# Eight gate blocks as single units between the score stages of an encoder step, SiLU by the exponential, six weight buffers

## The chip, the cores and the metric

The kernel runs on all 8 cores of one Trainium2 chip. The metric is device time in microseconds (us) of the slowest core; less is better. Engines: PE (TensorE, matmul), DVE (VectorE), ACT (ScalarE), POOL (GpSimd) and SP, whose queue issues the transfers. All data are 32-bit floats.

## The reference, cut to what matters

One layer of a streaming encoder, for 1024 prompt rows and 8 x 16 sample rows:

```
h = rms_norm(x);  [qa|ka|va|za|qb|kb|vb|zb] = h @ w_in
oA = sliding-window attention with sinks (8 heads, window 128)
oB = differential attention (4 heads, two softmax maps each), per-head rms_norm
mix = concat(oA * silu(za), oB * silu(zb)) @ w_out
x   = x + rms_norm(mix)
y   = x + sigmoid(x @ w_gate) * rms_norm(p @ w_ple)
```

Sample rows also attend to caches of 1024 (B) and 128 (A) older rows. Keys and values of the new rows are outputs too.

## The kernel before, in words

Each core owns 128 prompt rows and one sample batch of 16 rows: 144 columns ("own"). It computes keys and values of all 1040 rows itself. Features lie on partitions, rows along the free axis. The program of each engine is written out by hand, with semaphores; every engine works through its list in order.

**Big blocks on PE.** For each of the four B heads, a key block (`k0` to `k3`) and a value block (`v0` to `v3`) are projected for all 1040 rows in three matmul passes (`head_block`, lines 511 to 513), into one of two large PSUM tiles, `wide0` and `wide1`. The score matrices of a head (`scores`, line 589) use the same two tiles: `s20` and `s21` are the two maps of head 2. `WIDE` is the list of who uses which tile in which order; PE waits until the user before has been read out (`wide.free`). DVE reads the scores out (`bias`, line 1216: add the bias, take the minimum), and the values (`take_values`, lines 1192 and 1194).

**Small work on PE.** Transposes of probabilities (`turn`), of values (`turn_v`, with `turn_own` for the sample rows), the products with values (`average`), and for the sample rows `turn_sample`, `average_sample` (products with the cached values `vc0` to `vc3`) and `finish_sample`. They use two small PSUM banks, in the order of the list `BANKS`; ACT copies most results out.

**Gates.** z is projected for the 144 own columns only, in eight weight blocks `za0` to `za3` (window heads) and `zb0` to `zb3`, all behind the last value block `v3`, each 16 matmul records (line 537), into the wide tiles. ACT computes the sigmoid, POOL and DVE multiply.

**Tail.** ACT squares the four outputs and the picked sample output (`squares_of_rows`), DVE makes the per-head norm (`sub_norm`), PE turns the result (`turn_normed`), DVE multiplies with gate and gain into `merged` (lines 1412, 1416), PE merges with `w_out` (blocks `out0` to `out7`, line 756), sums squares (`add_squares`, line 737), and projects the layer embedding (`embed(i)`, line 728, four pairs of eight matmuls). DVE computes the norm of mix in a chain of small operations (lines 164 to 179), then `h`; then come the gate blocks (lines 768, 779) and the output.

**Transfers.** Weights and the B caches pass through `SLOTS` buffers of 512 KB in the order of `BLOCKS`; SP issues a block when the block `SLOTS` places before has been used (`wait_released`), in order, with stores and the load of the tail's data (`load_tail`: `w_ple`, `pT`, own columns of x, possible only when `v3` is projected, because it overwrites x) at set places between.

Of the kernel before, what the change touches and what calls it, by code (L numbers as in the profile page):

```python
# [81 lines left out]
BANKS = [(name, i % 2, 1, taken) for i, (name, taken) in enumerate(  # L82
# [103 lines left out]
def encoder_step(nc, xT, pT, w_in, w_out, w_gate, w_ple, gains, lam_in, sinks_a, sinks_s, consts, strip, band,  # L186
                 sample_b, sample_a, pick, is_map, kb_cache, vb_cache, ka_cache, va_cache,
                 yT, kT_out, vT_out, rolled_k, rolled_v):
    with ExitStack() as ctx:
# [32 lines left out]
        x_g = mk.sb("x_gained", [P, KT, NOWN])  # L222
        rms = mk.sb("rms", [P, TOK])
# [54 lines left out]
        turned_s = early[:, ROW_S:2 * ROW_S].rearrange("p (k c) -> p k c", c=P)  # L278
        bias_sb, bias_sa = early[:, 4096:4096 + TOK], early[:, 4096 + TOK:4096 + TOK + WIN + DSEQ]
# [145 lines left out]
        def _(sp):  # L425
# [36 lines left out]
            for dst, src in ((lam, lam_in), (sink_a, sinks_a), (sink_s, sinks_s), (band_sb, band), (map_sb, is_map),  # L462
# [4 lines left out]
                "kc1": lambda: (load_biases(), store_head(0), store_near()),  # L467
                "zb0": lambda: store_head(1), "vc2": lambda: store_head(2), "za0": lambda: store_head(3),
                "out5": lambda: load_tail(),
# [38 lines left out]
        def _(pe):  # L508
# [169 lines left out]
            def average_sample(caches):  # L678
                row = 2 * DSEQ
                if caches[0] == 0:  # L680
                    for source in ("tsa", "tsb", "tsc", "va"):
                        bank.out(pe, source)
                    bank.free(pe, "os")
                out_b, out_a = bank.at("os")[:, 0:P], bank.at("os")[:, P:2 * P]
                for i in caches:
                    wait_block(pe, f"vc{i}")
                    values = w_raw[slot_of(f"vc{i}")][:].rearrange("p (t c) -> p t c", t=2)
                    for t in range(2):
                        for n in range(BH):
                            rows = slice(n * row, (n + 1) * row)  # L690
                            last = pe.matmul(out_b[rows], turned_s[:, 2 * i + t, rows], values[:, t, n * P:(n + 1) * P],
                                             start=(i == 0 and t == 0), stop=False)
                    last.then_inc(block_used, 1)
                if caches[-1] < 3:
                    return
# [7 lines left out]
            def finish_sample():  # L703
# [3 lines left out]
                pe.matmul(bank.at("post")[0:BH * DSEQ, 0:P], pick_sb[:], o_b[:], start=True, stop=True)  # L707
# [33 lines left out]
            def merge_part(j, parts):  # L741
# [4 lines left out]
                if j == 6:  # L746
                    wide.out(pe, "za")
# [821 lines left out]
```

## Time and profile before

| | |
|---|---|
| median of 3 runs | 235.42 us (235.3 to 235.56) |
| profiled execution, own time | 235.63 us |
| its span on core 2, the slowest, which the profile shows | 233.8 us (cores 230.7 to 233.8) |
| busy, share of the span | PE 92%, DVE 44%, ACT 35%, POOL 26% |
| mean granted TensorE clock of core 2 | 0.982 |

A profiled execution lasts 1.8 us longer than the span of its slowest core; the median of the three runs is 0.2 us below it. Busy PE time counts overlapping matmuls up to their modelled ends, so short waits hide in it; waits are read from the timeline.

### The profile page before, as it was taken

Reading aid. Unit: us, or ns where it says so; the run is one execution under the profiler, and the core shown is the slowest. Engines: PE = TensorE matmul, PEld = TensorE weight load, DVE = VectorE, ACT = ScalarE, POOL = GpSimd, SP = SyncE. Lnnn points to the kernel's source line nnn. Section 1 sums busy time; section 2 is a strip of 40 time slices with the busy share of each in tenths; the row PEclk is TensorE's granted clock in tenths of the full one; section 3 lists DMA queues with packets and bytes.
Section 4 is the critical chain, followed back from the end, with each engine's and each line's share of the span. In section 5 each row is a group of like instructions: output and inputs, shape, how many; then the busy total and the mean of one; then the engine's idle time right before and its main releaser. Section 6 shows DMA issues by size and latency. Waiting matters only on the chain.

```text
span 233.8 us, 3810 instructions; the slowest of 8 cores (230.7 to 233.8 us)
## 1 busy us (share of the span) xinstructions
PE 215.0 (92%) x1572; PEld 200.3 (86%) x1572; DVE 102.2 (44%) x193; ACT 81.2 (35%) x153; POOL 61.9 (26%) x49
## 2 busy tenths in 40 slices
PE   8299999999799999899999799599999999798993
PEld 2299998999599889598998599499999999697993
DVE  0278995998390404422203640502201542129841
ACT  4469865106151051742300532133241631021310
POOL 2425710849080048470210080000000021102040
PEclk9769999999999999999999999999999999999999
DMA  5997999885494000330020913000058999992211
GB/s 108 233 363 192 279 296 269 235 271 189 128 311 114 3 1 0 90 118 0 3 90 8 278 78 102 13 3 0 0 188 274 278 324 297 331 345 100 93 50 50
DMA packets 14577, 35.65 MB, mean 152 GB/s; under 512 B 2768, under 2 KB 6736, under 8 KB 14432
## 3 DMA queue, kind: packets, MB, share of 16 engines
q1 hardware_dynamic: 14560, 35.41, 49.3%
q8 instruction: 12, 0.20, 0.3%
q14 instruction: 5, 0.04, 0.1%
HBM read 34.08 MB, written 1.44 MB: 152 GB/s over the span
## 4 chain that ended last, share of the span: by engine, by line
PE 79%; DMA 8%; DVE 6%; ACT 3%; issue 1%; POOL 1%; SPq 1%; DVEq 0%
PE wide L511 15%; PE wide L512 14%; PE wide L513 14%; PE wide L537 14%; DMA w_raw<-w_out 6%; PE wide L779 5%; PE bank L610 3%; DMA x_first<-xT 3%; PE wide L589 3%; PE wide L768 2%; PE wide L756 2%; DVE prob L1216 2%; PE bank L601 1%; PE bank L568 1%; POOL w_lo L1092 1%
## 5 line engine op out<-in xcount | busy, mean ns | idle before, releaser
L511 PE MATMUL wide<-x_hi,w_hi 128*128 128x384 f32 (+1 forms) x208 | 69.0, 332 | 9.4 <-DVE nmax L1216 4.1
L512 PE MATMUL wide<-x_lo,w_hi 128*128 128x384 f32 (+1 forms) x208 | 67.0, 322 | 0.0
L513 PE MATMUL wide<-x_hi,w_lo 128*128 128x384 f32 (+1 forms) x208 | 66.9, 322 | 0.0
L511 PEld LDWEIGHTS wide<-x_hi,w_hi 128*128 128x128 f32 x208 | 39.8, 191 | 13.4 <-issue 11.2
L512 PEld LDWEIGHTS wide<-x_lo,w_hi 128*128 128x128 f32 x208 | 39.8, 191 | 0.0
L513 PEld LDWEIGHTS wide<-x_hi,w_lo 128*128 128x128 f32 x208 | 39.6, 191 | 0.0
L537 PE MATMUL wide<-x_gained,w_raw 128*128 128x144 f32 x256 | 33.0, 287 | 0.0
L537 PEld LDWEIGHTS wide<-x_gained,w_raw 128*128 128x128 f32 x256 | 32.1, 190 | 0.5 <-issue 0.2
L1092 POOL TENSOR_TENSOR w_lo<-w_raw,w_hi 128x1024 fp32r<-128x1024 f32 x8 | 19.1, 2383 | 32.3 <-ACT w_hi L874 32.1
L756 PE MATMUL wide<-tail,w_raw 128*128 128x144 f32 x128 | 16.1, 287 | 1.6 <-DMA w_raw<-w_out 1.6
L756 PEld LDWEIGHTS wide<-tail,w_raw 128*128 128x128 f32 x128 | 15.8, 190 | 1.8 <-issue 1.8
L1151 POOL TENSOR_TENSOR tail<-tail 128x576 f32<-128x576 f32 x1 | 1.7, 1692 | 47.1 <-ACT tail L964 47.1
L1106 POOL TENSOR_SCALAR strip_sb<-strip_sb 128x1024 f32<-128x1024 f32 x3 | 8.3, 2775 | 16.5 <-DVE nmax L1216 16.5
L1192 DVE TENSOR_TENSOR k_near<-wide,rms 128x272 f32<-128x272 f32 x3 | 1.3, 442 | 25.8 <-PE wide L513 25.8
L874 ACT ACTIVATE w_hi<-w_raw 128x1024 fp32r<-128x1024 f32 x8 | 8.3, 1052 | 11.3 <-DMA w_raw<-w_in 10.4
L779 PE MATMUL wide<-tail,w_raw 128*128 128x144 f32 x96 | 11.9, 286 | 0.0
L779 PEld LDWEIGHTS wide<-tail,w_raw 128*128 128x128 f32 x96 | 11.8, 190 | 0.0
L1304 DVE TENSOR_SCALAR tail<-wide,gain 128x144 f32<-128x144 f32 x16 | 4.9, 360 | 14.5 <-ACT tail L957 14.5
L1167 DVE SCALAR_TENSOR_TENSOR x_lo<-x_first,gain,x_hi 128x1040 fp32r<-128x1040 f32 (+2 forms) x5 | 7.7, 1530 | 6.6 <-ACT x_hi L983 3.8
L908 ACT ACTIVATE prob<-prob,nmax 128x1024 f32<-128x1024 f32 x8 | 9.1, 1140 | 1.4 <-DVE nmax L1216 1.4
L1216 DVE CUSTOM_DVE_ANT_0 prob<-wide,strip_sb 128x1024 f32<-128x1024 f32 x8 | 9.5, 1222 | 0.0
L924 ACT ACTIVATE o<-bank,inv 128x128 f32<-128x128 f32 x4 | 1.5, 367 | 22.3 <-PE bank L610 22.3
(201 smaller groups left out, 291.7 us busy)
## 6 DMA issues: line engine op xcount, KB each, us to landing
w_raw<-w_in SPq DMA_DIRECT2D x24, 512.0 KB, 6.8
w_raw<-w_out SPq DMA_DIRECT2D x8, 512.0 KB, 7.4
w_raw<-w_gate SPq DMA_DIRECT2D x8, 512.0 KB, 10.2
w_raw<-kb_cache SPq DMA_DIRECT2D x4, 512.0 KB, 6.4
w_raw<-vb_cache SPq DMA_DIRECT2D x4, 512.0 KB, 4.3
x_first<-xT SPq DMA_DIRECT2D x3, 520.0 KB, 6.8
early<-xT SPq DMA_DIRECT2D x2, 520.0 KB, 12.2
tail<-w_ple SPq DMA_DIRECT2D x1, 1024.0 KB, 8.4
```

Source lines behind the costliest of these rows:

```text
L511: pe.matmul(out, hi, x_hi[:, k, columns], start=start, stop=False)
L512: pe.matmul(out, hi, x_lo[:, k, columns], start=False, stop=False)
L513: return pe.matmul(out, lo, x_hi[:, k, columns], start=False, stop=stop)
L537: last = pe.matmul(out, block(b)[:, k, :], moving[:, k, :], start=(k == 0), stop=(k == parts - 1))
L756: last = pe.matmul(in_pair(unit, j), block(f"out{j}")[:, k, :], merged[:, k, :], start=(k == first), stop=(k == end))
L779: last = pe.matmul(in_pair(unit, j), block(f"gate{j}")[:, k, :], h[:, k, :], start=(k == 0), stop=(k == KT - 1))
L874: act.activation(w_hi[SPLIT[b] % 2][:], block(b), ACT.Copy).then_inc(w_hi_done, 1)
L908: act.activation(prob_b[:, m, :], prob_b[:, m, :], ACT.Exp, scale=-1.0, bias=nmax[:, n, m:m + 1], accum_out=norm[:, n, m:m + 1]).then_inc( ...
L1092: pool.tensor_tensor(w_lo[s % 2][:], block(b), w_hi[s % 2][:].bitcast(F32), ALU.subtract).then_inc(w_lo_done, 1)
L1106: pool.tensor_scalar(strip_sb[:], strip_sb[:], 0.25, None, ALU.mult).then_inc(strip_ready, 1)
L1167: return dve.scalar_tensor_tensor(out=x_lo[:, k, part], in0=x_raw[k % NX][:, part], scalar=g_pre[:, k:k + 1], in1=x_hi[:, k, part].bitcast ...
L1216: dve.tensor_tensor_reduce(prob_b[:, m, :], flat(wide.at(f"s{n}{m}"))[:, 0:SEQ], strip_sb[:], 1.0, HIGHEST, ALU.add, ALU.min, nmax[:, n, m ...
```

## The change: what it does

- The eight z blocks become single units in the small banks (`gate_block`): `za0` ahead of `scores(0)`, `za1` ahead of `k1`, `za2` behind `v1`, `za3` between `scores(2)` and `v2`, `zb0` between `v2` and `scores(3)`, `zb1` behind `scores(3)`, `zb2` and `zb3` behind `v3`. DVE takes each out (`take_gate`).
- SiLU is z / (1 + exp(-z)): ACT takes the exponential (`exp_gates`, with the table that is loaded anyway), DVE adds 1, inverts and multiplies (`silu`), in three portions of 4, 2 and 2 blocks. Loads of the sigmoid and square-root tables ahead of the merge fall away. The POOL multiply of z falls away.
- The products with the cached values (`average_caches`) stand ahead of `v3`; the new rows' part (`average_own`) gets a bank of its own behind `zb3` and DVE adds it.
- `turn_sample` moves inside `v2`.
- The merge starts with the window half of `out0` and `out2`; `embed(0)` and `embed(1)` stand between that and `turn_normed`; `embed(2)` and `embed(3)` stay in the tail.
- Six weight buffers instead of seven; z lies in memory of its own. `load_tail` follows `out3` instead of `out5` in SP's list.

The core of the diff:

```diff
-SLOTS = 7
+SLOTS = 6
...
+            def gate_block(name):
+
+                bank.free(pe, name)
+                own_block(name, bank.at(name)[:, 0:NOWN], x_g)
...
+            gate_block("za0")
             scores(0)
             turn_own(0)
             turn_va()
+            gate_block("za1")
             head_block("k1", {5: [lambda: turn(0)], 7: [lambda: average(0)]})
...
             scores(2)
-            head_block("v2", {5: [lambda: turn(2)], 7: [lambda: turn_sample([0])]})
-            turn_sample([1, 2])
+            gate_block("za3")
+            head_block("v2", {2: [lambda: turn_sample([0])], 3: [lambda: turn_sample([1])], 4: [lambda: turn_sample([2])],
+                              6: [lambda: turn(2)]})
+            gate_block("zb0")
             scores(3)
-            head_block("v3", {1: [lambda: turn_v(2)], 3: [lambda: turn_own(2)], 5: [lambda: average(2)], 6: [lambda: turn(3)]})
...
+            gate_block("zb1")
+            average_caches()
+            head_block("v3", {2: [lambda: turn_sample_window()], 3: [lambda: turn_v(2)], 4: [lambda: turn_own(2)],
+                              6: [lambda: average(2)], 7: [lambda: turn(3)]})
+            gate_block("zb2")
+            turn_v(3)
+            turn_own(3)
+            gate_block("zb3")
+            average_own()
+            average(3)
+            pick_sample()
+
+            wide.out(pe, "s31")
+            merge_part(0, range(AG))
+            merge_part(2, range(AG))
+            embed(0)
+            embed(1)
+            turn_normed()
...
+            def exp_gates(units, first):
+
+                for unit in units:
+                    bank.out(act, unit)
+                these = slice(first, first + len(units))
+                act.activation(z_exp[:, these, :], z[:, these, :], ACT.Exp, scale=-1.0).then_inc(z_exp_done, 1)
...
             copy_v(3)
+            exp_gates(["zb2", "zb3"], AG + 2)
+            fetch_table(2, ACT.Sqrt)
+            act.wait_ge(terms, 5)
+            for n in range(3):
+                squares_of_rows(n)
             take(3)
...
+            def silu(n, first, count):
+
+                these = slice(first, first + count)
+                dve.wait_ge(z_exp_done, n)
+                dve.tensor_scalar(z_exp[:, these, :], z_exp[:, these, :], 1.0, None, ALU.add).then_inc(z_plus_one, 1)
+                dve.wait_ge(z_plus_one, n)
+                dve.reciprocal(z_exp[:, these, :], z_exp[:, these, :]).then_inc(z_inverse, 1)
+                dve.wait_ge(z_inverse, n)
+                dve.tensor_tensor(z[:, these, :], z[:, these, :], z_exp[:, these, :], ALU.mult).then_inc(silu_ready, 1)
```

On PE, around the scores of head 3, before the change (L675 turns sample probabilities, L589 is `scores(3)`, L511 the first matmul of `v3`):

```order
L675 MATMUL bank<-consts_sb,early 128x128 x7
L589 MATMUL wide<-k_near,qb 128x256 x2
L589 MATMUL wide<-k_far,qb 128x256 x2
L589 MATMUL wide<-k_far,qb 128x512 x2
L511 MATMUL wide<-x_hi,w_hi 128x272
```

The same place with the change (L511 is the last matmul of `v2`, L535 are `zb0` and `zb1`, L592 `scores(3)`, L693 the cached values, L696 and L697 the window's share, L509 the start of `v3`):

```order
L511 MATMUL wide<-x_hi,w_lo 128x384
L535 MATMUL bank<-x_gained,w_raw 128x144 x8
L592 MATMUL wide<-k_near,qb 128x256 x2
L592 MATMUL wide<-k_far,qb 128x256 x2
L592 MATMUL wide<-k_far,qb 128x512 x2
L535 MATMUL bank<-x_gained,w_raw 128x144 x8
L693 MATMUL bank<-w_raw,early 32x128 x32
L696 MATMUL bank<-va_c,early 128x128
L697 MATMUL bank<-own_a,early 128x128
L509 MATMUL wide<-x_hi,w_hi 128x272
```

Two gate blocks and the 32 cache products have moved between work whose PSUM tile DVE has to read out first.

On PE, from the sample's own rows to the merge, before (L699 own rows, L537 z blocks, L707 the pick, L715 and L718 `turn_normed`, L756 the merge):

```order
L699 MATMUL bank<-own_b,early 32x128 x4
L700 MATMUL bank<-va_c,early 128x128
L701 MATMUL bank<-own_a,early 128x128
L537 MATMUL wide<-x_gained,w_raw 128x144 x8
L707 MATMUL bank<-o_b,pick_sb 64x128
L708 MATMUL bank<-consts_sb,o_a 128x128
L537 MATMUL wide<-x_gained,w_raw 128x144 x16
L715 MATMUL bank<-consts_sb,tail 128x128 x4
L718 MATMUL bank<-consts_sb,tail 128x64
L537 MATMUL wide<-x_gained,w_raw 128x144 x8
L756 MATMUL wide<-tail,w_raw 128x144 x64
```

The same with the change, from `zb2` (L571 is `turn_v(3)` with `turn_own(3)`, L706 own rows, L613 `average(3)`, L720 the pick, L765 the merge, L740 the embeds, L727 and L730 `turn_normed`):

```order
L535 MATMUL bank<-x_gained,w_raw 128x144 x8
L571 MATMUL bank<-consts_sb,vT 128x128 x9
L535 MATMUL bank<-x_gained,w_raw 128x144 x8
L706 MATMUL bank<-own_b,early 32x128 x4
L613 MATMUL bank<-v_tok,turned 128x128 x8
L720 MATMUL bank<-o_b,pick_sb 64x128
L765 MATMUL wide<-z,w_raw 128x144 x8
L740 MATMUL wide<-tail 128x144 x8
L727 MATMUL bank<-consts_sb,tail 128x128 x4
L730 MATMUL bank<-consts_sb,tail 128x64
L765 MATMUL wide<-z,w_raw 128x144 x56
```

Behind the pick there stood 32 matmuls of z blocks and the transposes; now there stand two merge halves, two embeds and the transposes.

On ACT, from the copies of the last values to the norm's root, before (L896 and L902 copies of values, L924 the output of head 3, L952 squares, L1056 to L1058 the sample's results):

```order
L896 ACTIVATE v_tok<-bank 128x4x128 x2
L902 ACTIVATE own_b<-bank 16x128
L924 ACTIVATE o<-bank,inv 128x128
L952 ACTIVATE tail,ssq<-o 128x128 x4
L968 ACT_TABLE_LOAD
L968 ACTIVATE idle<-warm 128x1
L1056 ACTIVATE o<-bank 64x128
L1058 ACTIVATE oa<-bank 64x4x16 x2
L952 ACTIVATE tail,ssq<-o 64x128
L168 ACTIVATE sub_root<-sub_mean 128x5
```

The same with the change (L991 is the exponential of `zb2` and `zb3`, L975 squares, L947 the output of head 3, L1092 the sample's):

```order
L919 ACTIVATE v_tok<-bank 128x4x128 x2
L925 ACTIVATE own_b<-bank 16x128
L991 ACTIVATE early<-z 128x288
L995 ACT_TABLE_LOAD
L995 ACTIVATE idle<-warm 128x1
L975 ACTIVATE tail,ssq<-o 128x128 x3
L947 ACTIVATE o<-bank,inv 128x128
L975 ACTIVATE tail,ssq<-o 128x128
L1092 ACTIVATE o<-bank 64x128
L975 ACTIVATE tail,ssq<-o 64x128
L167 ACTIVATE sub_root<-sub_mean 128x5
```

The table load and three squares have moved behind the last gate block.

## Rows read from the trace of the kernel before

**Rows 1.** Merge stage: stretch, busy PE PEld DVE ACT POOL, PEclk, DMA share, GB/s.

```profile
190.70:207.30 16.60, 16.10 (x132) 15.91 (x131) 3.45 (x10) 3.16 (x6) 1.59 (x2) 1.00 0.97 323
```

**Rows 2.** PE timeline: start, us, line, operation, count, idle before and its releaser.

```profile
62.22 0.70 PE L589 MATMUL wide<-k_near,qb 64*128 64x256 f32 x4 [1.00 <-DVE qa L1186]
...
65.77 0.36 PE L511 MATMUL wide<-x_hi,w_hi 128*128 128x272 f32 x1 [0.97 <-DVE nmax L1216]
...
96.90 0.70 PE L589 MATMUL wide<-k_near,qb 64*128 64x256 f32 x4 [0.53 <-DVE vT L1194]
...
134.44 0.36 PE L511 MATMUL wide<-x_hi,w_hi 128*128 128x272 f32 x1 [1.56 <-DVE nmax L1216]
...
149.00 0.70 PE L589 MATMUL wide<-k_near,qb 64*128 64x256 f32 x4 [0.82 <-DVE vT L1194]
...
152.54 0.36 PE L511 MATMUL wide<-x_hi,w_hi 128*128 128x272 f32 x1 [1.55 <-DVE nmax L1216]
```

**Rows 3.** PE timeline from `v3`'s end to the merge.

```profile
167.67 2.12 PE L537 MATMUL wide<-x_gained,w_raw 128*128 128x144 f32 x16
169.63 1.04 PE L568 MATMUL bank<-consts_sb,vT 128*128 128x128 f32 x8
...
172.57 1.95 PE L610 MATMUL bank<-v_tok,turned 128*128 128x128 f32 x16
...
190.66 11.96 PE L756 MATMUL wide<-tail,w_raw 128*128 128x144 f32 x96
203.13 4.16 PE L756 MATMUL wide<-tail,w_raw 128*128 128x144 f32 x32 [0.50 <-DMA w_raw<-w_out]
```

**Rows 4.** ACT timeline behind `v3`.

```profile
170.26 1.09 ACT L896 ACTIVATE v_tok<-bank 128x512 f32<-128x512 f32 x2 [4.61 <-PE bank L568]
...
174.82 0.30 ACT L952 ACTIVATE tail<-o 128x128 f32<-128x128 f32 x1
...
176.11 1.28 ACT L968 ACT_TABLE_LOAD   x1
...
184.14 0.27 ACT L1056 ACTIVATE o<-bank 64x128 f32<-64x128 f32 x1 [6.54 <-PE bank L708]
184.32 0.45 ACT L1058 ACTIVATE oa<-bank 64x64 f32<-64x64 f32 x2
```

**Rows 5.** DVE timeline, the per-head norm and the merge's input.

```profile
185.23 0.17 DVE L164 TENSOR_SCALAR sub_mean<-ssq 128x5 f32<-128x5 f32 x1 [2.33 <-ACT tail L952]
...
187.11 0.27 DVE L1406 TENSOR_SCALAR tail<-o,sub_rstd 64x128 f32<-64x128 f32 x1
...
189.54 0.75 DVE L1412 SCALAR_TENSOR_TENSOR tail<-bank,gain_sub,tail 128x512 f32<-128x512 f32 x1 [1.29 <-POOL tail L1151]
190.20 0.28 DVE L1416 SCALAR_TENSOR_TENSOR tail<-bank,gain_sub,tail 128x64 f32<-128x64 f32 x1
```

**Rows 6.** Timeline of all engines, the norm of mix.

```profile
209.98 1.05 DVE L172 RECIPROCAL tail<-tail 128x144 f32<-128x144 f32 x1 [0.39 <-ACT tail L168]
...
210.75 0.79 POOL L1157 TENSOR_TENSOR tail<-tail 128x288 f32<-128x288 f32 x1 [6.80 <-ACT tail L957]
211.07 0.64 DVE L174 SCALAR_TENSOR_TENSOR tail<-tail 128x144 f32<-128x144 f32 x1
...
211.74 0.94 DVE L177 TENSOR_TENSOR tail<-tail 128x144 f32<-128x144 f32 x1
...
212.72 0.31 DVE L179 SCALAR_TENSOR_TENSOR tail<-tail 128x144 f32<-128x144 f32 x1
```

**Rows 7.** DVE timeline, taking out `v2`.

```profile
147.54 0.44 DVE L1192 TENSOR_TENSOR vT<-wide,rms 128x272 f32<-128x272 f32 x1 [9.05 <-PE wide L513]
```

**Rows 8.** Transfers: queue, count, size of one, median us from issue to landing.

```profile
tail<-xT SPq DMA_DIRECT2D x1, 576.0 KB, 11.6
```

**Rows 9.** The same for blocks issued between 54 and 58 us.

```profile
w_raw<-w_in SPq DMA_DIRECT2D x2, 512.0 KB, 4.1
```

**Rows 10.** All transfers into the weight buffers.

```profile
DMA to landing us min/median/max: 2.7/7.0/12.1
```

More of the change, by code:

```diff
@@ L62 @@
 HEAD = 2
-SLOTS = 7
+SLOTS = 6
 SPLIT = {"k0": 0, "v0": 1, "ka": 2, "va": 3, "k1": 4, "v1": 5, "k2": 6, "k3": 7, "v2": 8, "v3": 9}
 BLOCKS = (["k0", "v0"] + [f"qb{h}" for h in range(BH)] + ["ka", "va"] + [f"qa{g}" for g in range(AG)]
-          + ["k1", "v1", "k2", "k3", "v2"] + [f"kc{i}" for i in range(4)] + ["v3", "zb0", "zb1", "vc0", "vc1"]
-          + ["zb2", "zb3", "vc2", "vc3"] + [f"za{g}" for g in range(AG)]
+          + ["k1", "v1", "za0", "za1", "k2", "k3", "za2", "v2"] + [f"kc{i}" for i in range(4)]
+          + ["v3", "za3", "zb0", "zb1"] + [f"vc{i}" for i in range(4)] + ["zb2", "zb3"]
           + [f"out{j}" for j in range(KT)] + [f"gate{j}" for j in range(KT)])
@@ L466, in _ @@
             after = {
-                "kc1": lambda: (load_biases(), store_head(0), store_near()),
-                "zb0": lambda: store_head(1), "vc2": lambda: store_head(2), "za0": lambda: store_head(3),
-                "out5": lambda: load_tail(),
+                "za2": lambda: (load_biases(), store_head(0), store_near()),
+                "v3": lambda: store_head(1), "vc3": lambda: store_head(2), "out3": lambda: (load_tail(), store_head(3)),
             }
@@ L676, in turn_sample, with average_caches @@
                     last.then_inc(bank.full(unit), 1)
-            def average_sample(caches):
+            def average_caches():
                 row = 2 * DSEQ
[L680 to L683, printed above, removed]
+                for source in ("tsa", "tsb", "tsc", "va"):
+                    bank.out(pe, source)
+                bank.free(pe, "os")
                 out_b, out_a = bank.at("os")[:, 0:P], bank.at("os")[:, P:2 * P]
-                for i in caches:
+                for i in range(4):
                     wait_block(pe, f"vc{i}")
@@ L743, in merge_part @@
                 unit = f"mix{j // 2}"
-                if j % 2 == 0 and parts[-1] == KT - 1:
+                if j % 2 == 0 and parts[0] == 0:
                     pair.free(pe, unit)
-                if j == 6:
-                    wide.out(pe, "za")
                 wait_block(pe, f"out{j}")
@@ L950, in squares_of_rows @@
                 rows = slice(0, P) if n < BH else slice(0, BH * DSEQ)
-                bank.out(act, f"o{n}" if n < BH else "post")
+                bank.out(act, f"o{n}" if n < BH else "picked")
                 act.activation(normed[rows, n, :], o[rows, n, :], ACT.Square,
@@ L1037, in _ @@
             high("v3")
-            clear(2)
+            exp_gates([f"za{g}" for g in range(AG)], 0)
             for i, unit in enumerate(("tsa", "tsb", "tsc")):
@@ L1043, in _ @@
                                ACT.Copy).then_inc(bank.taken(unit), 1)
+            clear(2)
+            exponent(3)
+            exp_gates(["zb0", "zb1"], AG)
+            bank.ready(act, "post")
+            for m in range(2):
+                act.activation(oa[rows_of(m), :, P:NOWN],
+                               bank.at("post")[rows_of(m), m * HD:(m + 1) * HD].rearrange("p (g t) -> p g t", g=AG),
+                               ACT.Copy).then_inc(bank.taken("post"), 1)
             copy_v(2)
-            exponent(3)
             take(2)
@@ L1364, in _ @@
             take_queries(qa, "qa", "qa")
+            take_gate("za0", 0)
             dve.wait_ge(terms, 5)
@@ L1377, in _ @@
             take_values(1)
+            take_gate("za2", 2)
             bias(1)
@@ L1384, in _ @@
             bias(2)
+            take_gate("za3", 3)
             divide_sample()
             weigh(2)
+            silu(1, 0, AG)
             take_values(2)
+            take_gate("zb0", AG)
             bias(3)
-            weigh(3)
-            take_values(3)
+            take_gate("zb1", AG + 1)
             bank.ready(dve, "os")
@@ L1395, in _ @@
             dve.tensor_scalar(o_a[:], bank.at("os")[:, P:2 * P], inv_s[:, 1:2], None, ALU.mult).then_inc(bank.taken("os"), 1)
-            take_z("zb", 4)
+            weigh(3)
+            silu(2, AG, 2)
+            for unit in ("oa0", "oa1", "post"):
+                bank.out(dve, unit)
+            dve.wait_ge(silu_ready, 1)
+            dve.tensor_tensor(z[:, 0:AG, :], z[:, 0:AG, :], oa[:], ALU.mult).then_inc(merged_a, 1)
+            take_values(3)
+            take_gate("zb2", AG + 2)
+            take_gate("zb3", AG + 3)
+            bank.ready(dve, "own")
+            dve.scalar_tensor_tensor(out=o_b[:], in0=bank.at("own")[:, 0:P], scalar=coef_s[:, 0:1], in1=o_b[:],
+                                     op0=ALU.mult, op1=ALU.add).then_inc(bank.taken("own"), 1)
+            silu(3, AG + 2, 2)
             dve.wait_ge(ssq_ready, BH + 1)
```

130 lines of the change are left out of this document (48 added, 82 removed), and 12 rows, old and new, of tables (BANKS, WIDE).

## The prediction, made before the result was known

> **What bounds the kernel now.** I read the timeline of PE first, for its idle times, then those of the other engines at these places, then the transfers. PE is busy nearly everywhere, so the time is PE's work plus its waits. Between 61 and 153 us six waits have one pattern [rows 2]: a score stage or the block behind it needs a wide PSUM tile that DVE is still reading out (1.00, 0.97, 0.53, 1.56, 0.82 and 1.55 us). From the end of `v3` at 167.67 to the merge at 190.66 PE never waits, since eight z blocks lie there [rows 3]. In the merge the transfers run at 0.97 of their time [rows 1], and PE waits once, 0.50 us, for a block of `w_out` [rows 3]. Behind it comes a chain of small DVE operations that PE's next large work needs [rows 6].
>
> **The change, part by part.**
>
> *Six z blocks as fillers.* A block takes 1.96 us (167.67 to 169.63) [rows 3], more than any of the six waits, and needs only loaded weights and a small bank. `za0` and `za1` lie on the waits of 1.00 and 0.97, `za2` on 0.53, `za3` on 1.56, `zb0` on 0.82, `zb1` with the cached values on 1.55. Their work is not new, only moved, so all 6.43 us is won if three things hold. *Weights:* with six buffers `za0` is issued when `qa0` has been used and needed after `qa1`, a `turn_v`, `qa2` and `qa3`, 3 x 1.96 + 0.9 = 6.8 us later; blocks issued in that stretch land in 4.1 [rows 9]; the median of all is 7.0 and the longest 12.1 [rows 10], so 0 to 5.3 us late. I take 0, since no transfer queues there. All other fillers have over 8 us. *Banks:* each filler's bank has been emptied before it starts, by my replay of `BANKS`. *DVE:* the first `silu`, ahead of `take_values(2)`, costs an add and a multiply of 576 columns, at most 0.8 each (0.75 for 512 [rows 5]), and a reciprocal of at most four times 1.05, the price of 144 columns [rows 6]: 5.8 us. DVE idled 9.05 us there [rows 7], and its cover grows with `v2`. Without cover it would push `scores(3)` and all behind it. The second portion is half as long and lies in `v3`. Value: 6.43.
>
> *Weights in the merge.* `out0` to `out3` now replace the cached values, used before `v3`, so they land 20 us before the merge; `out6` and `out7` have 8.8 us each (rival 2). The wait of 0.50 goes.
>
> *POOL beside the norm of mix.* Two DVE operations took 0.64 and 0.94 us where one of that size takes 0.31; the first ended at 211.71, just behind a POOL add that ran from 210.75 to 211.54 [rows 6]; a second add followed at once. These adds sum squares of the embeds. With `embed(0)` and `embed(1)` done early, the first add comes in the merge and the second at the squares of `embed(2)`, some 1.5 us earlier than now, beside DVE's first step out of PSUM and the start of the reciprocal. Won: 0.33 + 0.63 = 0.96; at worst nothing. The reciprocal of before ran 0.28 us into a POOL add and POOL's add kept its 0.79, so these two don't hold each other up here [rows 6]. The Trainium skill's page "SBUF — State Buffer", section "Who interferes with whom", says that DVE and POOL share a pair of ports as an exclusive lock, and that a DVE instruction with one SBUF input outside the two-port modes doesn't take it. By that rule the sum stands; by a lock for every DVE instruction the reciprocal would start at the add's end, under 0.1 us later.
>
> *`turn_own(3)` right behind `turn_v(3)`.* Before, a z block stood between them. Both, and `zb3` behind, now wait for ACT to empty the two banks: ACT's copies end at 171.35, 1.72 after the transposes began at 169.63 [rows 3, 4]; with 0.15 for the hand-over `zb3` can start 1.87 after, where PE has 1.0 of work. New wait: 0.9.
>
> *The end of the attention.* Call the end of `zb3` zero. DVE takes it out by 0.35 (0.3 and a hand-over), ACT takes the exponential by 0.8, loads the table (1.28) and idles through its dummy: 2.25. Three squares at 0.30: 3.15. The output of head 3 (ready at 0.5 + 1.9 = 2.4) and its square: 3.7. The sample's copy and square take 184.14 to 185.23 without the two `oa` copies of 0.45 [rows 4, 5]: 4.4. DVE's last SiLU portion (at most 0.5 + 2.1 + 0.5) ends by 4.0, ahead of that. The norm takes 185.23 to 187.38, 2.15 [rows 5]: 6.55; hand-over and transposes 0.75: 7.3; the two products 0.94 (189.54 to 190.48) [rows 5] and a hand-over: 8.4. Then the rest of the merge can start. PE has in these 8.4 us: own rows 0.2, average 1.8, pick 0.35, two merge halves and two embeds of eight matmuls (0.98 each, half a z block) 3.9, transposes 0.65: 6.9. New waits: 1.5. Before, the z blocks `za2` and `za3` covered this chain. ACT is what sets it: table load and squares stood under z blocks before.
>
> *Two embeds ahead of the merge.* They are PE work on the path now, 2 x 0.98 = 1.96. Before, `embed(0)` stood between two sums of squares, where `embed(2)` stands now, and `embed(1)` beside DVE's norm of mix, where it was free. They fill what would else be wait, so 1.5 + 1.96 is what DVE's and ACT's chain costs.
>
> *The rest.* Two table loads on ACT and POOL's product fall away beside other work: 0; without that cover each load would give 1.28 back. Pick, window transposes, cache products and merge halves are moved at equal size.
>
> *Sum.* Won 6.43 + 0.50 + 0.96 = 7.89; lost 0.9 + 1.5 + 1.96 = 4.36; net 3.5. The profiled execution took 235.63 us (span 233.8 and 1.8 around it): 232.1. The median of the runs shown lies 0.2 below that one: **231.9**, 1.5% less. 0.2% (0.47 us) is about what a measurement of this kernel can tell from no change.
>
> **The rivals.**
>
> 1. *The tail's data come late.* `load_tail` can't start before `v3` ends, and `embed(0)` is now needed 1.96 + 1.87 + 1.96 + 4.6 = 10.4 us behind that (before, some 40). Its third transfer, the own columns of x, is issued about 1.0 later and took 11.6 [rows 8]: 12.6, late by 2.2, and 0.1 of it was idle anyway: 234.0. Against it: those 11.6 were spent behind queued `w_out` blocks, at 0.97 busy [rows 1]; now the queue is empty and blocks of nearly the size land in 4.1 [rows 9]. The Trainium skill, "DMA: Bandwidth & Descriptors", "Why small descriptors are slow (HBM only)", gives about 3 cycles of overhead per packet on trn2; for pieces of 576 B, 18 beats of 32 B, that is an estimated sixth more. By that rule alone this transfer wouldn't be late. Chance 0.15.
> 2. *Slower: six buffers starve the merge.* `out6` is issued when `out0` has been used and needed after `out1`, a half and three blocks: 4.5 x 1.96 = 8.8 us. At the longest landing of 12.1 [rows 10] it is 3.3 late, and the 3.5 are gone; from 12.3 on the change costs time; at 14 it is 5.2 late: 237.1. For it: the merge is where transfers are busiest. Against it: four `w_out` blocks are out of that queue, and the median is 7.0. Chance 0.07.
> 3. *The fillers don't fill.* If each filler's own hand-overs (weights, bank, reading out) cost half a microsecond, 3.0 of 6.43 goes back: 234.9, no change. Nothing in the replay asks for it. Chance 0.06.
> 4. *The chain behind `zb3` is shorter than I price it*, since ACT and PE overlap more, or merge and embeds leave no gap: the 2.4 of new waits shrink to 0.7: 230.2. Chance 0.12.
>
> **How the numbers follow.** The forecast has 0.60, with a range of its own from 231.0 to 232.9 (0.5 on each of the new waits, the POOL term at nothing). With rivals 1 and 4 the range is 230.2 to 234.1. Faster: 0.60 + 0.15 + 0.12 = 0.87; within 0.2%: rival 3, rounded, 0.05; slower: rival 2, rounded, 0.08.
>
> **What would show it.** Right: no idle of PE at the first matmul of `k1`, `v2`, `v3` and of `scores(0)`, `scores(1)`, `scores(3)`; `v3` ending some 8 us later (176) and the merge's rest starting near 190.5, as before; two gaps on PE around `turn_normed` near 0.1 and 1.1, one of 0.9 ahead of `zb3`; L173 and L176 of the new file near 0.31. The step behind `zb3` is wrong if ACT's squares end elsewhere than 4.4 after it. A wait of `embed(0)` for the tail's transfer shows rival 1; one of the merge for `w_out`, rival 2. I am wrong if the fillers' waits return on the banks, or if the chain behind `zb3` is off by over a microsecond.

## The result, and the profile after

The changed kernel took 232.17 us (median of four runs, 231.24 to 232.86) beside 235.49 for the kernel before on the same chip: a ratio of 0.986, with an interval of 0.983 to 0.990. The forecast was 231.9, with a range of 230.2 to 234.1. In the first of the three sets of runs below (mean granted clock 0.91 to 0.95 on every core) and in many executions of the third the clock was lower for long stretches, the kernel before's too, so a time there stands only beside the time of before in its own set, and a ratio leaves out the executions that stand out as slow.

The profiled execution took 232.44 us (span 230.6 on core 6, one of the two slowest). PE's waits on that core, without three of its start-up, in us in total, times and longest:

```profile
...
PE wide L777 <- DVE tail L1471: 1.8, 1, 1.8
PE wide L765 <- DVE z L1450: 1.0, 1, 1.0
...
PE wide L740 <- DMA tail<-xT: 0.7, 1, 0.7
PE wide L509 <- DVE nmax L1240: 0.6, 1, 0.6
PE wide L509 <- DVE k_far L1218: 0.4, 1, 0.4
PE bank L535 <- ACT v_tok L919: 0.3, 1, 0.3
```

All six waits of [rows 2] are gone, and so is the one for `w_out` of [rows 3]. (At the places of the two L509 PE waited 0.5 and 0.4 in the kernel before as well, the first time for POOL.) Three entries are new: L765, the rest of the merge, for DVE's last product; L740, `embed(0)`, for the own columns of x; L535, `zb3`, for ACT. One has grown, from 0.34: L777, the first gate blocks, for `h`. The timeline of PE from the end of `v3` on, the same core (start, time, instructions, idle ahead of them):

```profile
173.78 2.12 PE L535 MATMUL bank<-x_gained,w_raw 128*128 128x144 f32 x16
175.74 1.61 PE L571 MATMUL bank<-consts_sb,vT 128*128 128x128 f32 x9
177.64 2.23 PE L535 MATMUL bank<-x_gained,w_raw 128*128 128x144 f32 x16 [0.29 <-ACT v_tok L919]
179.80 0.43 PE L706 MATMUL bank<-own_b,early 128*32 128x128 f32 x8
...
185.57 2.23 PE L740 MATMUL wide<-tail 128*128 128x144 f32 x16 [0.67 <-DMA tail<-xT]
187.64 0.60 PE L727 MATMUL bank<-consts_sb,tail 128*128 128x128 f32 x4
...
189.45 13.96 PE L765 MATMUL wide<-z,w_raw 128*128 128x144 f32 x112 [1.00 <-DVE z L1450]
203.24 0.65 PE L749 MATMUL bank<-tail,consts_sb 128*128 128x144 f32 x4
...
209.38 5.83 PE L777 MATMUL wide<-tail,w_raw 128*128 128x144 f32 x32 [1.78 <-DVE tail L1471]
215.05 1.14 PE L788 MATMUL wide<-tail,w_raw 128*128 128x144 f32 x8
```

`zb2`, the transposes of v, `zb3`, the own rows; then the embeds, the transposes of the normed rows (L727), the rest of the merge, the sums of squares, the gate blocks. Read the last two rows: `gate0` and `gate2` take 5.67 us from start to start. The same rows of core 2:

```profile
209.18 4.16 PE L777 MATMUL wide<-tail,w_raw 128*128 128x144 f32 x32 [1.78 <-DVE tail L1471]
213.17 3.10 PE L788 MATMUL wide<-tail,w_raw 128*128 128x144 f32 x24
```

Here they take 3.99, as on all cores before. The stretches of core 6 tell why (length, busy time of PE, its weight loads, DVE, ACT, POOL; then the granted clock, the DMA share and GB/s):

```profile
208.20:209.20 1.00, 0.00 (x0) 0.00 (x0) 0.88 (x3) 0.00 (x0) 0.00 (x0) 1.00 0.00 0
210.00:210.60 0.60, 0.60 (x4) 0.60 (x4) 0.54 (x2) 0.00 (x0) 0.00 (x0) 0.50 0.00 0
213.00:214.00 1.00, 1.00 (x11) 1.00 (x10) 0.61 (x3) 0.60 (x2) 0.00 (x0) 1.00 0.00 0
```

PE stood idle for 1.78 us; then the granted clock is 0.50, the lower level of 1.2 GHz, and 1.00, the level of 2.4 GHz, again by 213. Six of the eight cores show this (all but 2 and 7), none of before. It costs 5.67 - 3.99 = 1.68 us. In before PE idled 0.34 us at this place (core 2):

```profile
214.23 4.16 PE L768 MATMUL wide<-tail,w_raw 128*128 128x144 f32 x32 [0.34 <-DVE tail L1438]
```

The work of ACT and DVE behind `zb3`, which ended at 179.80 (core 6): DVE's mean (L163) is the answer to [rows 5].

```profile
180.31 0.44 ACT L991 ACTIVATE early<-z 128x288 f32<-128x288 f32 x1 [2.57 <-DVE z L1305]
180.77 1.28 ACT L995 ACT_TABLE_LOAD   x1
182.17 0.29 ACT L975 ACTIVATE tail<-o 128x128 f32<-128x128 f32 x1
183.05 0.35 ACT L947 ACTIVATE o<-bank,inv 128x128 f32<-128x128 f32 x1
184.03 0.31 ACT L975 ACTIVATE tail<-o 64x128 f32<-64x128 f32 x1
```

```profile
183.12 0.46 DVE L1315 TENSOR_TENSOR z<-z,early 128x288 f32<-128x288 f32 x1
184.46 0.17 DVE L163 TENSOR_SCALAR sub_mean<-ssq 128x5 f32<-128x5 f32 x1 [0.88 <-ACT tail L975]
186.34 0.27 DVE L1441 TENSOR_SCALAR tail<-o,sub_rstd 64x128 f32<-64x128 f32 x1
188.36 0.75 DVE L1446 SCALAR_TENSOR_TENSOR z<-bank,gain_sub,z 128x512 f32<-128x512 f32 x1 [1.75 <-PE bank L727]
```

The squares are done 4.66 behind `zb3` (forecast 4.4), the last SiLU portion 3.8 (by 4.0). In the norm of mix, against [rows 6], L173 and L176 took 0.31 each, and POOL's second add had come earlier, at 205.40.

Stage by stage on core 2, the core of the rows of before, where the clock held:

| stretch | before | after |
|---|---|---|
| end of `qa3` to end of `v3` | 106.45 | 114.40 |
| end of `v3` to end of merge | 39.45 | 29.31 |
| end of merge to first gate blocks | 7.11 | 6.14 |
| first gate blocks | 3.99 | 3.99 |
| sum | 157.00 | 153.84 |

So 3.16 us were won there, on core 6 with the lower clock 2.48 (158.15 to 155.67), on core 0 1.57 (156.33 to 154.76). The other 0.70 of the 3.2 us by which core 6 became shorter lie ahead of `qa3`'s end (60.08 before, 59.38 after). In a second profile of the changed kernel (`x_after`, below) the cores reach that point between 58.1 and 60.9, so these 0.70 are not shown to be the change's.

### The profile page after: what moved, and what is told of

It reads as the page before. It is cut to its first block, busy times and chain, and to the rows that moved or that the text cites. A ratio compares the mean times of both kernels' runs of the same rounds, so it can differ in the third digit from the quotient of the medians.

```text
span 230.6 us, 3826 instructions; the slowest of 8 cores (227.7 to 230.6 us)
## 1 busy us (share of the span) xinstructions
PE 216.6 (94%) x1572; PEld 201.4 (87%) x1572; DVE 112.5 (49%) x204; ACT 78.7 (34%) x149; POOL 59.5 (26%) x48
## 4 chain that ended last, share of the span: by engine, by line
PE 85%; DMA 7%; DVE 4%; SPq 1%; ACT 1%; issue 1%; DVEq 0%
PE wide L509 15%; PE wide L510 14%; PE wide L511 14%; PE wide L535 7%; PE wide L765 6%; PE bank L535 5%; PE wide L788 5%; DMA tail<-xT 5%; PE wide L592 3%; DMA x_first<-xT 3%; PE wide L777 3%; PE bank L613 2%; PE bank L604 2%; PE wide L740 1%; PE bank L571 1%; PE bank L644 1%
## 5 line engine op out<-in xcount | busy, mean ns | idle before, releaser
L509 PE MATMUL wide<-x_hi,w_hi 128*128 128x384 f32 (+1 forms) x208 | 69.0, 332 | 5.4 <-DVE x_lo L1191 3.4
L511 PE MATMUL wide<-x_hi,w_lo 128*128 128x384 f32 (+1 forms) x208 | 66.9, 322 | 0.0
L509 PEld LDWEIGHTS wide<-x_hi,w_hi 128*128 128x128 f32 x208 | 39.7, 191 | 7.6 <-issue 5.9
L511 PEld LDWEIGHTS wide<-x_hi,w_lo 128*128 128x128 f32 x208 | 39.5, 190 | 0.0
L1181 POOL TENSOR_TENSOR tail<-tail 128x288 f32<-128x288 f32 x4 | 3.1, 794 | 60.4 <-ACT tail L980 60.4
L535 PEld LDWEIGHTS bank<-x_gained,w_raw 128*128 128x128 f32 x128 | 16.3, 190 | 2.3 <-issue 1.5
L535 PE MATMUL bank<-x_gained,w_raw 128*128 128x144 f32 x128 | 17.4, 289 | 0.3 <-ACT v_tok L919 0.3
L765 PE MATMUL wide<-z,w_raw 128*128 128x144 f32 x128 | 16.2, 287 | 1.0 <-DVE z L1450 1.0
L765 PEld LDWEIGHTS wide<-z,w_raw 128*128 128x128 f32 x128 | 15.8, 190 | 1.3 <-issue 1.3
L535 PEld LDWEIGHTS wide<-x_gained,w_raw 128*128 128x128 f32 x128 | 15.9, 190 | 0.3
L535 PE MATMUL wide<-x_gained,w_raw 128*128 128x144 f32 x128 | 16.2, 286 | 0.0
L788 PE MATMUL wide<-tail,w_raw 128*128 128x144 f32 x96 | 11.9, 286 | 0.0
L788 PEld LDWEIGHTS wide<-tail,w_raw 128*128 128x128 f32 x96 | 11.8, 190 | 0.0
L1191 DVE SCALAR_TENSOR_TENSOR x_lo<-x_first,gain,x_hi 128x1040 fp32r<-128x1040 f32 (+2 forms) x5 | 7.2, 1437 | 7.2 <-ACT x_hi L1010 3.6
```

Of the source, the lines that this page charges most:

```text
L509: pe.matmul(out, hi, x_hi[:, k, columns], start=start, stop=False)
L511: return pe.matmul(out, lo, x_hi[:, k, columns], start=False, stop=stop)
L535: last = pe.matmul(out, block(b)[:, k, :], moving[:, k, :], start=(k == 0), stop=(k == parts - 1))
L765: last = pe.matmul(in_pair(unit, j), block(f"out{j}")[:, k, :], merged[:, k, :], start=(k == 0), stop=(k == KT - 1))
L788: last = pe.matmul(in_pair(unit, j), block(f"gate{j}")[:, k, :], h[:, k, :], start=(k == 0), stop=(k == KT - 1))
L1191: return dve.scalar_tensor_tensor(out=x_lo[:, k, part], in0=x_raw[k % NX][:, part], scalar=g_pre[:, k:k + 1], in1=x_hi[:, k, part].bitcast ...
```

## The experiments

Each run is the changed kernel with one edit, unless said otherwise. The diffs show the core of an edit; lines that only carry the new order into the lists of the other engines and of the banks are left out. `e1` to `e4` ran as one set (before 243.87 us), `x_after` to `e8` as a second (235.62), `e9` to `e12` as a third (253.21).

**Matmuls in the idle ahead of the gate blocks (`e1`).**

```diff
+pair.free(pe, "gate0")
+for _ in range(6):
+    pe.matmul(in_pair("gate0", 0), ones, mix_square[:, 0, :], start=True, stop=True)
 gate_first()
```

> The changed kernel with six extra matmuls of 144 columns on PE (about 6 x 0.245 = 1.47 us, their output overwritten later) in the idle of 1.78 us ahead of the first gate blocks; nothing else differs. Theory A: the lower granted clock in the first gate blocks comes from that idle; then they take 4.0 us start to next on all eight cores instead of 5.67 on six of them, and the slowest core ends 1.6 us earlier: about 230.6. Rival B: the clock falls for another reason (the load of the stage, a neighbour); then most cores still show 5.7 us there and the time stays at 232.2.

Ratio to before 0.986 (0.982 to 0.990). The first gate blocks, from first to last start, took 3.9 to 4.5 us on all eight cores; in the two runs of the same set that kept the idle (`e3`, `e4`) five of 16 cores took 5.6 or 5.7. Core 6 of `e4`, then of this run (min, median, max ns; first and last start):

```profile
L777 PE MATMUL wide<-tail,w_raw x32: 286/322/464, 213.8 to 219.5; 128*128 128x144 f32 x32
```

```profile
L777 PE MATMUL wide<-tail,w_raw x32: 286/322/322, 213.9 to 218.2; 128*128 128x144 f32 x32
```

The trace is for theory A, by none of eight cores against five of 16. The time doesn't show it: theory A said 1.6 us less, and the ratio is the changed kernel's, within an interval of 0.4%, some 1 us, either way.

**`embed(1)` back behind the first sums (`e2`).**

```diff
 embed(0)
-embed(1)
 turn_normed()
...
-embed(2)
+embed(1)
 for i in (KT - 2, KT - 1):
     add_squares("mixsum", mix_square, mix_squared, KT // 2, i)
+embed(2)
 embed(3)
```

> The changed kernel with embed(1) put back behind the first sums of squares, embed(2) and embed(3) one step later; PE then idles about 0.8 us ahead of the first gate blocks. Theory A (idle brings the clock down): first gate blocks at 4.0 us on all cores, 1.67 back; the chain of ACT and DVE still sets the start of the rest of the merge, so nothing is won or lost there (its wait grows from 1.0 to 2.0 where embed(1) is gone); POOL's adds come later again and may give back up to 0.96 in the norm of mix: 230.5 to 231.5. Rival B (the clock falls for another reason): 5.7 us stay and the time is 232.2 to 233.1.

Ratio 0.988 (0.983 to 0.994). Idle ahead of the gate blocks 0.5 to 0.7; these took 3.8 to 4.4 on every core. The merge waited 1.00 as ever, and a new 0.7 to 0.8 stood ahead of the transposes of the normed rows: the chain of ACT and DVE now came last. Behind these two idles the loss of clock was back, at another place. On cores 0 to 3 and 5 the granted clock was 0.50 for the first part of the merge's rest (core 0: 193.8 to 197.2), which took 16.2 to 16.7 us there and 14.6 to 14.8 on the other three. Core 0:

```profile
193.29 16.55 PE L765 MATMUL wide<-z,w_raw 128*128 128x144 f32 x112 [1.00 <-DVE z L1450]
```

On every core the collision with POOL was back, too (core 0):

```profile
214.03 0.84 DVE L173 SCALAR_TENSOR_TENSOR tail<-tail 128x144 f32<-128x144 f32 x1
```

```profile
213.91 0.79 POOL L1181 TENSOR_TENSOR tail<-tail 128x288 f32<-128x288 f32 x1 [0.98 <-ACT tail L980]
```

Theory A for the first gate blocks and for POOL, where the stretch from the merge's end to the gate blocks took 7.1 instead of 6.55 in `e3`. But theory A held the clock's loss to be won back, and on five cores it had only moved to the merge; a ratio that is no better fits that.

**The embeds without the wait for x (`e3`).**

```diff
-sp.dma_start(x_own, xT[:, :, OWN]).then_inc(tail_in, 16)
+sp.dma_start(x_own, xT[:, :, OWN]).then_inc(x_own_in, 16)
-pe.wait_ge(tail_in, 16 * 3)
+pe.wait_ge(tail_in, 16 * 2)
-dve.wait_ge(tail_in, 16 * 3)
+dve.wait_ge(x_own_in, 16)
```

> The changed kernel with a semaphore of its own for the own columns of x, so that the embeds wait only for their weights and inputs. Theory A: the waits of 0.5 to 0.7 us on three cores were for that third transfer alone; they go, the rest of the merge starts 8.7 us behind zb3 on all cores, and since two of the three are the slowest cores the time falls by 0.5 to 0.7 to about 231.6. Rival B: the weights of the embeds themselves land as late (one queue, all three together); the waits stay within 0.1 and the time at 232.2.

Ratio 0.987 (0.983 to 0.991). No core waits for the tail's data, nor does one of the 16 in the two later runs with this edit (`e5`, `e10`); of the runs with six buffers, both embeds ahead of the merge and without it, the changed kernel shows such a wait on three cores, `e1`, `x_after`, `e6` and `e9` on two or more, `e4` on one (1.0). On all eight cores the merge's rest starts 8.7 behind `zb3`. So the third transfer was what those waits were for; the time doesn't show it, within an interval of 0.4% either way.

**Squares of heads 0 to 2 earlier on ACT (`e4`).**

```diff
 clear(3)
+act.wait_ge(terms, 5)
+wide.ready(act, "v3")
+for n in range(3):
+    squares_of_rows(n)
 copy_v(3)
 exp_gates(["zb2", "zb3"], AG + 2)
 fetch_table(2, ACT.Sqrt)
-act.wait_ge(terms, 5)
-for n in range(3):
-    squares_of_rows(n)
 take(3)
```

> The changed kernel with the squares of the outputs of heads 0 to 2 on ACT ahead of its copies of v of head 3, out of the chain behind zb3. Theory A (the chain behind zb3 on ACT and DVE sets the start of the rest of the merge): on the five cores without a wait for the tail's data it starts 7.8 instead of 8.7 us behind the end of zb3; on the three with one nothing moves (PE is held by the embeds), so the slowest core and the time stay at 231.9 to 232.2. Rival B: PE's own work or the DVE part of the chain sets it, and it stays at 8.7 everywhere.

Ratio 0.987 (0.983 to 0.991). ACT and DVE are done sooner (core 0: the mean 4.05 behind `zb3`, the normed rows by 191.98), but PE comes to the transposes only at 192.68, held by its own order, and the merge's rest starts 8.71 behind `zb3`, no earlier. That is rival B on the six cores where no wait holds the embeds; theory A's 7.8 was wrong.

**The changed kernel again (`x_after`).**

> The changed kernel itself, beside the next three on their chip. Both theories: about 0.986 of the kernel before. If the idle of 1.8 us ahead of the first gate blocks lets the granted clock fall, some cores show 5.6 us or more for these blocks and others 4.0; if the fall had to do with one execution alone, none does here.

232.0 us, ratio 0.986 (0.983 to 0.989). Cores 0, 5 and 6 took 5.5 us from first to last start for the first gate blocks, the other five 3.8 to 3.9, all with 1.8 of idle ahead. So the idle doesn't force the fall.

**Four edits together (`e5`).** The edits of `e3` and `e4`, and

```diff
 embed(0)
-embed(1)
 turn_normed()
+embed(1)
...
-for j in range(2):
-    add_squares("plesum", ple_square, ple_added, 2, j)
-for j in (KT - 2, KT - 1):
-    add_squares("plesum", ple_square, ple_squared, KT // 2, j)
+for j in range(KT):
+    add_squares("plesum", ple_square, ple_squared, j // 2 + 1, j)
```

> The changed kernel with four edits: the squares of heads 0 to 2 ahead of the copies of v of head 3; the embeds not waiting for the own columns of x; embed(1) behind the transposes of the normed rows, beside DVE's two products; and all eight squares of the embeds summed by PE, with no POOL adds for them. Theory A (PE's order holds the transposes, then DVE's products hold the merge, then the idle ahead of the gate blocks costs clock): the wait of 1.0 at the merge goes, the rest of the merge starts 1.0 earlier behind zb3 (7.7 instead of 8.7), the idle ahead of the gate blocks falls from 1.8 to 0.8, and these take 4.0 to 4.4 us on every core; 1.0 to 3.3 us less than the changed kernel on the same chip, a ratio to before near 0.976. Rival B (the chain of ACT and DVE sets the start and the clock falls anyway): a wait stands ahead of the transposes instead, and the gain stays under 0.5 us.

230.4 us, ratio 0.978 (0.975 to 0.981), by the ratios 1.9 us less than the changed kernel: this version beats both. PE on core 2:

```profile
183.40 1.14 PE L740 MATMUL wide<-tail 128*128 128x144 f32 x8
184.71 0.66 PE L727 MATMUL bank<-consts_sb,tail 128*128 128x128 f32 x4 [0.17 <-DVE tail L1440]
185.50 1.25 PE L740 MATMUL wide<-tail 128*128 128x144 f32 x8
186.59 13.95 PE L765 MATMUL wide<-z,w_raw 128*128 128x144 f32 x112
206.51 4.16 PE L777 MATMUL wide<-tail,w_raw 128*128 128x144 f32 x32 [1.07 <-DVE tail L1470]
```

The merge's wait of 1.00 is gone, since `embed(1)` lies on it; its rest starts 8.13 behind `zb3`'s end at 178.46, 0.6 sooner (I had said 1.0). The idle fell to 1.1 (said 0.8), and all eight cores took 3.8 or 3.9 for the first gate blocks; no core fell to 0.50 in the merge either. What each of the four edits gave alone this run doesn't say.

**One filler off its wait (`e6`).**

```diff
 gate_block("za0")
+gate_block("za1")
 scores(0)
 turn_own(0)
 turn_va()
-gate_block("za1")
 head_block("k1", ...)
```

> The changed kernel with za1 right behind za0, ahead of scores(0), instead of between turn_va and k1. Theory A (a filler wins just the wait on which it lies): the wait of k1 for a wide tile comes back at 0.97 us, all else as in the changed kernel: 1.0 us more. Rival B (the six waits went since the stages as a whole are spaced out): k1 waits less than 0.3 us and the time is that of the changed kernel.

233.5 us, ratio 0.991 (0.988 to 0.995), 0.5% or 1.2 us above the changed kernel's. The first matmul of `k1`, core 2:

```profile
67.05 0.36 PE L509 MATMUL wide<-x_hi,w_hi 128*128 128x272 f32 x1 [1.41 <-DVE nmax L1240]
```

Theory A: the wait is back. It is 0.44 longer than in [rows 2], since DVE began to read the scores 0.63 behind their end instead of 0.20. In the changed kernel it is 0.62, so this edit didn't bring that; what did, these runs don't say.

**Five weight buffers (`e8`).**

```diff
-SLOTS = 6
+SLOTS = 5
```

> The changed kernel with five weight buffers instead of six. Theory A (blocks of w_out land in about 8.1 us and with six buffers have 8.8 us each, so six just do): with five each has 6.9 us, and out5, out6 and out7 come 0.3 to 1.2 late each, some of it more where the queue is shared: 1 to 4 us more than the changed kernel, as waits of the merge for w_out, while the z blocks in the score stages stay without waits. Rival B (the transfers of the merge only fill the time that the buffers give them and shrink with it): no wait, and the time of the changed kernel.

235.6 us, ratio 0.998 (0.994 to 1.002): by the ratios 1.2% or 2.8 us dearer than six, the size that theory A gave, but not where it said. No core waits for a block of `w_out`. All wait for the tail's x, which is issued behind `out3` and so later (0.4 to 2.7 us), and three for a z block. Behind these waits the granted clock was 0.50 for a while on cores 0, 5 and 6 (core 5: 189.4 to 196.2), a part of the price that neither theory held. Core 3:

```profile
PE wide L740 <- DMA tail<-xT: 1.8, 1, 1.8
PE bank L535 <- DMA w_raw<-w_in: 1.3, 1, 1.3
```

**`turn_own(3)` behind `zb3` (`e9`).**

```diff
 turn_v(3)
-turn_own(3)
 gate_block("zb3")
-average_own()
+turn_own(3)
 average(3)
-pick_sample()
+average_own()
 merge_part(0, range(AG))
+pick_sample()
 merge_part(2, range(AG))
```

> The changed kernel with turn_own(3) behind zb3 instead of ahead of it (own rows averaged behind average(3), the pick between the two merge halves). Theory A (the 0.9 us charged to turn_own ahead of zb3 is ACT's second copy, for which the bank waits): zb3 starts 1.1 to 1.3 us behind the start of turn_v(3) instead of 1.90, and the rest of the merge starts 0.5 to 0.8 earlier behind that point (10.6 to 10.9 us instead of 11.3 to 11.4); 0.5 to 0.8 us less than the changed kernel (ratio to before near 0.983). Rival B (the chain of ACT and DVE behind the copies sets the end, and these copies are not earlier): zb3 starts earlier, the merge's rest within 0.2 of where it did, and the time is that of the changed kernel.

Ratio 0.988 (0.979 to 0.997), too wide to tell; the trace tells. Core 2:

```profile
175.30 1.22 PE L571 MATMUL bank<-consts_sb,vT 128*128 128x128 f32 x8
176.59 2.23 PE L535 MATMUL bank<-x_gained,w_raw 128*128 128x144 f32 x16
179.31 2.02 PE L613 MATMUL bank<-v_tok,turned 128*128 128x128 f32 x16 [0.38 <-ACT own_b L925]
186.92 0.66 PE L727 MATMUL bank<-consts_sb,tail 128*128 128x128 f32 x4 [0.56 <-DVE tail L1441]
188.79 13.96 PE L765 MATMUL wide<-z,w_raw 128*128 128x144 f32 x112 [1.00 <-DVE z L1450]
```

`zb3` starts 1.29 behind the transposes, as theory A says, and the merge's rest 13.49 behind them: 12.80 in the changed kernel where nothing waits for the tail (core 0: 174.79 to 187.59). (The expectation's 11.3 to 11.4 for it is not what that trace shows.) The 0.6 won ahead of `zb3` is more than lost behind it, 0.38 and 0.56 of it in two new waits. DVE's list has the own rows ahead of the SiLU, and the SiLU ahead of the norm; with the own rows later, the norm's mean comes 6.06 behind `zb3` instead of 4.66. Both theories fall: the order as changed is the better one.

**The same on top of the four edits (`e10`).**

> The version of four edits (ratio 0.978 in its run) with turn_own(3) behind zb3 as well. Theory A: another 0.5 to 0.8 us off, a ratio to before near 0.975, first gate blocks at 3.9 us on every core. Rival B (own rows and pick come later now, and DVE's SiLU behind them): the products wait for the SiLU, and the gain is under 0.2 us or lost.

There is no ratio for this run. On core 2 the merge's rest starts 13.50 behind the transposes, 12.20 in `e5` (174.39 to 186.59), with 1.54 of wait ahead of L727. Rival B in what it foretold for the gain, and more: 1.3 us lost. What waits is the transposes, for the norm behind the SiLU, and not the products.

**All embeds behind the merge (`e12`).** `embed(0)` again between the sums, the other three behind them.

> The changed kernel with all four embeds behind the merge, as in the kernel before. Theory A (ACT's and DVE's chain behind zb3 ends just where PE's own order does): without the two embeds PE waits about 2.0 us ahead of the transposes of the normed rows and the merge's rest starts at the same 8.7 us behind zb3; the embeds then fill the idle ahead of the first gate blocks (under 0.5 us is left), which take 3.9 us on every core; the POOL adds come back beside the norm of mix (L173 and L176 at 0.6 to 0.95 instead of 0.31). Sum: 0.2 for the embeds, up to 0.96 for POOL, 1.67 back from the clock on the cores that lose it: between 0.5 us less and 1.2 us more than the changed kernel, ratio 0.984 to 0.991. Rival B (the embeds were a cost on the path): the merge's rest starts 1.5 to 2.0 us earlier behind zb3, and the time falls by over 1.5 us.

The time (ratio 1.012, 1.003 to 1.021) lies outside both theories. In the profiled execution the granted clock was 0.50 for the first part of the merge's rest on cores 0, 3, 4 and 5, behind the idle of 1.8 that the embeds had filled, and 0.81 on cores 2 to 5 from 195.7 to 199.3 on. In each of the seven runs some core had a mean clock of 0.956 or less, and the other kernels of the set also had runs without such a core; that the edit brings the 0.81 isn't ruled out. Cores 1, 6 and 7 ran at full clock. Core 1, and behind it the merge's rest of core 0:

```profile
185.82 0.66 PE L727 MATMUL bank<-consts_sb,tail 128*128 128x128 f32 x4 [1.77 <-DVE tail L1439]
187.69 13.96 PE L765 MATMUL wide<-z,w_raw 128*128 128x144 f32 x112 [1.00 <-DVE z L1448]
208.59 4.16 PE L777 MATMUL wide<-tail,w_raw 128*128 128x144 f32 x32 [0.34 <-DVE tail L1467]
```

```profile
189.27 15.63 PE L765 MATMUL wide<-z,w_raw 128*128 128x144 f32 x112 [1.01 <-DVE z L1448]
```

On core 1 the merge's rest starts 12.80 behind the transposes of v (174.89), to 0.01 where it does with the embeds: they had lain on a wait. From there to the gate blocks it takes 20.90, in the changed kernel 19.93 (core 0: 187.59 to 207.52): 0.97 more, and the rows show what it is:

```profile
205.43 0.64 DVE L173 SCALAR_TENSOR_TENSOR tail<-tail 128x144 f32<-128x144 f32 x1
206.10 0.94 DVE L176 TENSOR_TENSOR tail<-tail 128x144 f32<-128x144 f32 x1
```

```profile
205.11 0.80 POOL L1179 TENSOR_TENSOR tail<-tail 128x288 f32<-128x288 f32 x1 [6.06 <-ACT tail L979]
206.09 0.79 POOL L1179 TENSOR_TENSOR tail<-tail 128x288 f32<-128x288 f32 x1 [0.18 <-ACT tail L979]
```

Both DVE operations end 0.16 behind a POOL add. The first gate blocks took 3.8 or 3.9 us on the four cores that ran them at full clock. Theory A for the path, not for the time.

## Why the prediction was right, and where not

The mechanisms that it sums were there, and the time came within 0.3 us. Step by step:

- *Six fillers, 6.43:* shown. All six waits went; `v3` ended 7.95 us later behind `qa3`'s end on core 2 (said: some 8; it ended at 173.73 and not at 176, since `qa3` had ended 1.89 sooner); and taking one filler off its wait brought that wait back (`e6`).
- *Weights, 0.50:* gone on the five cores that had it, and worth more on cores 1 and 6, where it was 1.5 and 1.6 in before. Rival 2 didn't come: no wait for `w_out` with six buffers, none with five.
- *POOL, 0.96:* 0.97 in the trace, taken back whole by `e12`. The Trainium skill's page "SBUF — State Buffer", section "Who interferes with whom", says that a DVE instruction with two inputs in SBUF contends with a POOL instruction that reads there. The trace agrees: 0.31 against 0.64 and 0.94, and in `e12` the reciprocal with its one input again ran 0.28 into the add and kept its 1.05.
- *`turn_own(3)`, 0.9:* the size was right, `zb3` starting 1.90 behind the transposes (said 1.87). But it isn't a price of that order alone: the other order costs 0.7 more (`e9`).
- *The chain behind `zb3`, 8.4:* mis-sized. It is 8.73 on four of the five cores without a tail wait (8.82 on core 5), and 9.49 to 9.65 on cores 1, 2 and 6. ACT's part took 0.26 longer (4.66 for 4.4), and PE's work up to the transposes is 6.91, not 6.25 (core 0: 178.85 to 185.76, no idle). What stands in the sum is the waits, 1.5. By the chain's own figures these are 0.4 ahead of the transposes (6.65 against 6.25) and 1.1 behind, not the 0.1 and 1.1 named as signs; they were none and 1.00, so this term was charged 0.5 too much. The two ends, PE's order and ACT's chain, fall together: shortening one alone gives nothing (`e4`), both give 0.6 (`e5`).
- *Two embeds, 1.96, filling what would be wait:* shown by `e12`.
- *Rival 1, the tail's data:* part of it came, 0.5 to 0.7 on cores 1, 2 and 6 instead of 2.1. Given 0.15 and treated as all or nothing, it should have stood in the sum with a small price.
- *The step that failed* is the sentence that `embed(1)` stood "beside DVE's norm of mix, where it was free". It cost nothing there, but it was what kept PE busy. With it gone PE idled 1.78 us instead of 0.34, and on six cores the next stage ran partly at the clock of 0.50: 1.68 us that no term held.

Over all profiled executions the first gate blocks took 5.5 us or more on 16 of 56 cores with 1.4 to 1.8 us of idle ahead of them, and on none of 48 with 1.1 or less. That is the gate stage alone. Where an edit put more idle ahead of the merge's rest, the clock fell to 0.50 around its start instead: on 15 of the 40 cores of `e2`, `e8`, `e9`, `e10` and `e12`, behind 1.5 to 2.8 us of idle in one or two pieces, and on none of the changed kernel's. What picks the cores is open, and no single edit shows what filling an idle is worth in the kernel's time. The Trainium skill's page "TensorE: Matmul & The Clock Gate", section "Part 1: The HAM clock gate", says that a gate passes half of the pulses or all, by how busy PE has lately been. The trace agrees with the two levels, 0.50 and 1.00; the 0.81 of the first set and of `e12` is a third.

So the total came out partly by luck, by errors of opposite sign. On cores 1 and 6, two of the three slowest before, the wait for `w_out` that went was not 0.5 but 1.5 and 1.6. Core 6 before:

```profile
PE wide L756 <- DMA w_raw<-w_out: 1.6, 1, 1.6
```

For this core the account is: 3.5 as forecast, 1.1 more from that wait, 0.7 ahead of `qa3`'s end, 0.5 charged too much for the chain, less 0.7 for the wait for x and 1.7 for the clock. That makes 3.4, and 3.2 were measured.

## What to carry over

When work is taken out of a stretch in which an engine only fills a wait, price what that engine does next at the lower clock too; an edit that only moves the idle can move the loss with it (`e2`, `e12`). Where two chains end together, an edit to one shows nothing by itself; look for the wait behind the point where they meet, and put existing work on it. A sum made on one core should ask what the slowest core waited for.

## What the runs showed of the hardware

- An idle of 1.8 us on PE was followed, on some cores, by a stretch at a granted clock of 0.50 that cost 1.68 us, and on others by none, in the same execution. Idles of 0.7 to 0.8 and 1.0 us with 0.9 us of work between them were followed by one on five of eight cores (`e2`).
- DVE operations with two inputs beside a POOL add waited for its end and ended 0.16 or 0.17 us behind it: 0.64, 0.94 and 0.84 instead of 0.31.
- A reciprocal of 288 columns took 1.95 us, against 1.05 for 144.
